# One order of ScalarE's work for every seven-product pair, a split tap, and a later wait for half of the residual

## The chip, the cores and the metric

The kernel runs on one core of one Trainium2 chip. The metric is the device time of one launch in microseconds, as the median of several runs. All matrix products run on TensorE; VectorE, ScalarE and GpSimd prepare operands and empty PSUM; nearly all transfers are issued from SyncE's queue.

## The reference, cut to what matters

One decoder layer for 1024 prompt tokens and 32 sample tokens (8 sequences of 4), in float32. The mixers come first and end in a residual x. The change lies in the feed-forward part that follows:

```python
h2 = rmsnorm(x, norm2_g)
up = h2 @ ffn_up                                        # 1024 -> 2 x 2816
g_ff, u_ff = split(causal_dwconv(up_ext, ffn_conv_w, ffn_conv_b), 2)   # 3 taps
x = x + (silu(g_ff) * u_ff) @ ffn_down                  # 2816 -> 1024
```

The sample tokens have their own two rows of history before them. The tokens stand side by side in the free dimension, 1056 of them; 1072 with the history.

## The kernel before, in words

The 2816 channels are 22 blocks of 128. Block e needs a gate product and an up product. The first four blocks (NPL = 4) are plain products, each split into three float32r passes (high by high, high by rest, rest by high). The other 18 (NST = 18) are called pairs here, pair 0 to pair 17: gate and up weights of a block together form a 2 by 2 scheme of halves, and seven half-size products p0 to p6 replace eight. Each of the seven needs an operand of weights in `slots[0..6]`, as a high part and a remainder.

For each pair k, these engines work:

- GpSimd (`split_pair`, L1223) makes four sums of weights, s1 (L1230), s2 (L1231), s3 (L1236) and s4 (L1241), and seven remainders r0 to r6 (L1211), in the order s1, s2, r0, r1, r2, s3, r3, r4, r5, s4, r6. A remainder r_n needs the high part that ScalarE has cast.
- ScalarE (`cast`, L1606, the operation at L1624) makes the high parts, cast 0 to cast 6. Cast 1 needs s2, cast 3 needs s3, cast 4 needs s1, cast 6 needs s4; 0, 2 and 5 read loaded weights. Cast n of a pair also needs product n of the pair before to be done, for there is one slot.
- TensorE (`strassen`, L2983) runs p0 to p6, 24 matmuls of 264 columns each. p2 also waits until the first bank pair has been copied out (`left_save`, L1654, on ScalarE).
- ScalarE also does `first_half_out` (L1660), the first convolution tap (`first_tap`, L1568: a copy of history at L1577, then the tap at L1585) and the SiLU (`gate_silu`, L1590). VectorE does the two later taps (`later_tap`, L2241, with a small copy at L2248 and two operations at L2250), the emptying of PSUM (`part_out` L2315, `second_half_out` L2323 to L2325) and the product of gate and up (`ffn_product`, L2257 and L2258).

The gate tap `first_tap(.., 0, ..)` in pair k belongs to the block whose last half comes out of p6 of pair k-1; so it waits for VectorE's `second_half_out` of pair k-1. VectorE does that after the up half's later taps of pair k-1, `later_tap(e, 1, ..)`, which stand last in its pair (L2354).

Each engine executes its list in the order in which it is written. ScalarE's list for a pair is `st_pair` (L1662). Before the change it has three forms. In pair 0 its own casts 3 to 6, then casts 0 to 2 of pair 1. In pair 1 its own casts 3 to 6, then all seven casts of pair 2, the last four behind the up half's tap. From pair 2 on all seven casts of the next pair, spread over this pair:

```python
# pair k from 2 on, before
left_save(q);  cast(nxt, 0);  first_tap(gate);  cast(nxt, 1);  cast(nxt, 2)
gate_silu;  first_half_out;  cast(nxt, 3..5);  first_tap(up);  cast(nxt, 6)
```

Pairs 2 to 15 run in a loop of two pairs a turn on ScalarE and VectorE, pairs 2 to 17 on GpSimd and TensorE. Behind the pairs comes the down projection (`down`, L3013): 24 sets of six matmuls for each of 11 groups of two blocks; VectorE adds each set to the residual `x_acc` (`ffn_sums`, L2370). Its weights are split on GpSimd (`split_down`, L1253) and its activations on ScalarE and VectorE (`act_upper`, L1707; `act_lower`, L2356). The residual comes back from memory in two transfers, `ld_x1[0]` and `ld_x1[1]`, of four blocks of 128 channels each.

Of the kernel before, what the change touches and what calls it, by code (L numbers as in the profile page):

```python
# [47 lines left out]
NFF = FF // P  # L48
FH = 2
NPL = 4  # L50
# [122 lines left out]
def decoder_layer(nc, a, o):  # L173
# [452 lines left out]
    ld_s, ld_dn, ld_a, ld_x1 = ([sem(f"{name}{n}") for n in range(2)] for name in ("ld_s", "ld_dn", "ld_a", "ld_x1"))  # L626
# [19 lines left out]
    def pair_of(q, more=0):  # L646

        return q[0] * 2 + (q[1] + more)
# [46 lines left out]
    def down_sets():  # L695

        return [(m, c) for m in range(KD) for c in range(3)]
# [582 lines left out]
    def _(act):  # L1280
        od = Order(act, act_own)
# [64 lines left out]
        for job in jobs_a:  # L1346
            s = job[:2]
# [105 lines left out]
        for c in range(NT + 1):  # L1453
            s = ("ssd", c)
            r = rows_of(c)
            n = c % 2
# [149 lines left out]
        def cast(q, raw, n):  # L1606

            first = isinstance(q[0], int) and pair_of(q) == 0
            gate, up = pair_raw[raw]
            src = (gate[:, 0:KH, :], s_tmp[1][:, :, :], gate[:, KH:KD, :], s3_tmp[:, :, :],  # L1610
                   s_tmp[0][:, :, :], up[:, KH:KD, :], s6_tmp[:, :, :])[n]
            if first and n == 0:
                act.wait_ge(up_full, 2 * NPL - 1)
            elif first and n == 2:
                act.wait_ge(up_full, 2 * NPL)
            elif first and n == 4:
                act.wait_ge(right_split, 6)
            elif not first:
                act.wait_ge(p_full, of(q, 7, n + 1 - 7))
            if n in (0, 2, 5):  # L1620
                act.wait_ge(ld_s[raw], q[0] * 32 + 32)
            else:
                act.wait_ge(s_added, of(q, 4, {1: 2, 3: 3, 4: 1, 6: 4}[n]))
            od.run(sc.activation(slots[n][:, 0, :, :], src, ACT.Copy), s_cast)  # L1624
# [37 lines left out]
        def st_pair(q, nxt=None):  # L1662

            i, s = q
            first = isinstance(i, int) and pair_of(q) == 0
            e = pair_of(q, NPL)
            left_save(q)
            raw = (s + 1) % 2
            if first:
                plain_tap(NPL - 1, 1)  # L1670
                cast(q, s, 3)
                gate_silu(NPL - 1, 2 * NPL - 1)
                for n in range(4, 7):
                    cast(q, s, n)
                first_half_out(q, 2 * NPL - 1)
                cast(nxt, raw, 0)
                first_tap(e, 1, None, (u_read, of(q, 5, 4)), 2 * NPL)
                cast(nxt, raw, 1)
                cast(nxt, raw, 2)
                return  # L1680
            second = isinstance(i, int) and pair_of(q) == 1
            if nxt is not None and not second:
                cast(nxt, raw, 0)
            first_tap(pair_of(q, NPL - 1), 0, None, (u_read, of(q, 5, 0)), of(q, 2, 2 * NPL - 2))
            if second:
                for n in range(3, 6):
                    cast(q, s, n)
            elif nxt is not None:
                cast(nxt, raw, 1)
                cast(nxt, raw, 2)  # L1690
            gate_silu(None, of(q, 2, 2 * NPL))
            first_half_out(q, of(q, 2, 2 * NPL))
            if second:
                cast(q, s, 6)
                for n in range(3):
                    cast(nxt, raw, n)
            elif nxt is not None:
                for n in range(3, 6):
                    cast(nxt, raw, n)
            else:  # L1700
                act_upper(0, 0)
            first_tap(e, 1, None, (u_read, of(q, 5, 4)), of(q, 2, 2 * NPL - 1))
            if nxt is not None:
                for n in range(3 if second else 6, 7):
                    cast(nxt, raw, n)

        def act_upper(i, s):  # L1707

# [8 lines left out]
        od.peel()  # L1717
        st_pair((0, 1), (1, 0))
        with act.Fori(1, NST // 2 - 1) as i:
            od.enter(i, 1, [(s_cast, 14)], times=2)  # L1720
            st_pair((i, 0), (i, 1))
            st_pair((i, 1), (i + 1, 0))
        od.leave(NST // 2 - 2)
# [35 lines left out]
    def _(dve):  # L1759
        od = Order(dve, dve_own)  # L1760
# [480 lines left out]
        def later_tap(e, k, ready, taps=(1, 2)):  # L2241

            blk = ffn_kinds(e)[k][1]
            x, w = ext[k], FE_W - FH
            if 1 in taps:
                dve.wait_ge(cv0_done, ready)
                last = x[:, SEQ:SEQ + 9 * (FH + NQ)].rearrange("p (s n) -> p s n", s=9)[:, :, 0:FH]
                od.run(v.tensor_copy(fstate[:, bass.ds(blk, 1), :].rearrange("p o (s n) -> p (o s) n", s=9), last))  # L2248
            for j in taps:
                od.run(v.scalar_tensor_tensor(cv[k][:, 0:w], x[:, j:j + w], pv[:, bass.ds(blk + (PV_FW + 2 * NFF * j), 1)],  # L2250
                                              cv[k][:, 0:w], ALU.mult, ALU.add), cv_taps if j == FH else None)

        def ffn_product(done):

            dve.wait_ge(silu_done, done)
            (gate, gate_new), (up, up_new) = spaced(cv[0]), spaced(cv[1])
            od.run(v.tensor_tensor(gate, gate, up, ALU.mult))  # L2257
            od.run(v.tensor_tensor(act_n[:, :].rearrange("p (s n) -> p s n", s=NB), gate_new, up_new, ALU.mult), prod_done)  # L2258
# [13 lines left out]
        def quarter_lower(q):  # L2272

            dve.wait_ge(right_upper, q + 4)
            src = x_part(*((0, 0), (1, 0), (1, 1), (0, 1))[q])
            od.run(v.tensor_tensor(hq_lo[q][:, :, :], src, hq_hi[q][:, :, :].bitcast(F32), ALU.subtract),
                   right_split)
# [26 lines left out]
        ffn_product(3)  # L2304
        ffn_tokens(3, 0)
        quarter_lower(Q_B11)
        later_tap(3, 0, 7)
        ffn_tokens(3, 1)
        quarter_lower(Q_B21)
        quarter_lower(Q_T3)  # L2310
# [6 lines left out]
        def second_half_out(q, n, k, add):  # L2317

            dve.wait_ge(p_full, of(q, 7, n + 1))
            x = ext[k]  # L2320
            cut = SEQ - TH - CC
            new = x[:, FH + SEQ:FE_W].rearrange("p (s n) -> p s n", s=NB)[:, :, FH:FH + NQ]
            od.run(v.tensor_tensor(x[:, FH + TH:FH + TH + CC], z_dst(0), add[:, 0:CC], ALU.add))  # L2323
            od.run(v.tensor_tensor(x[:, FH + TH + CC:FH + SEQ], pt[1][:, 0:cut], add[:, CC:CC + cut], ALU.add))
            od.run(v.tensor_tensor(new, pt[1][:, cut:CC].rearrange("p (s n) -> p s n", s=NB),  # L2325
                                   add[:, CC + cut:TH].rearrange("p (s n) -> p s n", s=NB), ALU.add), u_read)

        def st_pair(q, extra=None):

            i, s = q  # L2330
            first = isinstance(i, int) and pair_of(q) == 0
            e = pair_of(q, NPL)
            if not first:
                second_half_out((i, s - 1), 6, 0, u2)
            dve.wait_ge(x_read, of(q, 2, 1))
            part_out(q, 1, by_bank(u2), by_bank(e1))
            if first:
                quarter_lower(Q_B22)
                later_tap(NPL - 1, 1, 2 * NPL, (1,))
            else:  # L2340
                later_tap(pair_of(q, NPL - 1), 0, of(q, 2, 2 * NPL))
            part_out(q, 3, by_bank(u3), by_bank(e1))
            if first:
                later_tap(NPL - 1, 1, None, (2,))
            else:
                ffn_product(pair_of(q, NPL))
            second_half_out(q, 4, 1, u3)
            if first:
                ffn_product(NPL)
            part_out(q, 5, by_bank(ext[1][:, FH:FH + TH]), by_bank(e1))  # L2350
            if extra is not None:
                extra()
            else:
                later_tap(e, 1, of(q, 2, 2 * NPL + 1))  # L2354
# [8 lines left out]
        def ffn_sums(i, s, sets, lo=0, hi=24, last=False):  # L2363

            for n in range(lo, hi):
                m, c = sets[n]
                dve.wait_ge(dn_full, i * 48 + (24 * s + n + 1))
                t0, t1 = sum_tokens(c)
                dst = x_acc[:, m, t0:t1]
                od.run(v.tensor_tensor(dst, dst, sum_bank(n, t1 - t0, last), ALU.add), dn_done)  # L2370
# [9 lines left out]
        st_pair((NST // 2 - 1, 0))  # L2380
        st_pair((NST // 2 - 1, 1), lambda: act_lower(0, 0))
        second_half_out((NST // 2 - 1, 1), 6, 0, u2)
        dve.wait_ge(ld_x1[0], 16)
        dve.wait_ge(ld_x1[1], 16)
        later_tap(NFF - 1, 1, 2 * NFF - 1, (1,))
        ffn_sums(0, 0, down_sets(), 0, 2)
        later_tap(NFF - 1, 1, None, (2,))
        ffn_sums(0, 0, down_sets(), 2, 4)
# [1 line left out]
        ffn_sums(0, 0, down_sets(), 4, 7)  # L2390
        later_tap(NFF - 1, 0, None, (2,))
        ffn_sums(0, 0, down_sets(), 7, 11)
        ffn_product(NFF)
        ffn_sums(0, 0, down_sets(), 11, 15)
        act_lower(0, 1)
# [716 lines left out]
```

## Time and profile before

| what | before |
|---|---|
| median of 3 runs | 1894.92 us (1894.72 to 1897.4) |
| the profiled execution's own time | 1894.7 us |
| its span | 1892.7 us |
| mean granted TensorE clock | 0.987 |
| busy, share of the span | TensorE 95%, VectorE 53%, GpSimd 40%, ScalarE 27% |
| slices 26 to 33 of 40 (the pairs) | GpSimd 8 tenths, VectorE 5 to 7, ScalarE 4 |

The span is the time from the first to the last instruction; 2.0 us of the launch lie outside it. A slice is 47.3 us long. A busy share is a mean over stages with different limits, so the stage of the pairs has to be read by itself: in the timeline of each engine a row has the start in us, the duration in us, the engine, the line of the kernel, the operation, its operands, and in brackets how long the engine had been idle and what ended that. Matmuls overlap one another, so durations of matmuls do not add up.

### The profile page before, as it was taken

Reading aid. Unit: us, or ns where it says so; the run is one execution under the profiler, and the core shown is the slowest. Engines: PE = TensorE matmul, PEld = TensorE weight load, DVE = VectorE, ACT = ScalarE, POOL = GpSimd, SP = SyncE. Lnnn points to the kernel's source line nnn. Section 1 sums busy time; section 2 is a strip of 40 time slices with the busy share of each in tenths; the row PEclk is TensorE's granted clock in tenths of the full one; section 3 lists DMA queues with packets and bytes.
Section 4 is the critical chain, followed back from the end, with each engine's and each line's share of the span. In section 5 each row is a group of like instructions: output and inputs, shape, how many; then the busy total and the mean of one; then the engine's idle time right before and its main releaser. Section 6 shows DMA issues by size and latency. Waiting matters only on the chain.

```text
span 1892.7 us, 31722 instructions
## 1 busy us (share of the span) xinstructions
PE 1805.1 (95%) x11890; PEld 1727.6 (91%) x11890; DVE 1010.3 (53%) x1454; ACT 512.2 (27%) x717; POOL 760.7 (40%) x622
## 2 busy tenths in 40 slices
PE   5889999999999988999999999989999999899998
PEld 4888978888899977999999999979999999799997
DVE  4674244425623335222225369957666667766666
ACT  5201033414321113110112032444444444110012
POOL 2223220012233332333433233588888886333330
PEclk9899999999999998999999999999999999999999
DMA  4121221022222221223224431132222224422302
GB/s 128 46 54 27 58 76 39 12 62 68 62 65 68 69 82 57 79 73 86 65 73 111 125 103 57 61 93 73 79 67 84 73 79 183 169 91 90 108 2 92
DMA packets 167650, 146.09 MB, mean 77 GB/s; under 512 B 14598, under 2 KB 150507, under 8 KB 167526
## 3 DMA queue, kind: packets, MB, share of 16 engines
q1 hardware_dynamic: 163468, 130.73, 23.0%
q10 hardware_dynamic: 4092, 14.13, 2.0%
q8 instruction: 60, 0.98, 0.2%
q14 instruction: 30, 0.25, 0.0%
HBM read 111.59 MB, written 33.21 MB: 77 GB/s over the span
## 4 chain that ended last, share of the span: by engine, by line
PE 66%; POOL 12%; DVE 12%; issue 4%; ACT 2%; DMA 2%; POOLq 0%; ACTq 0%; SPq 0%; DVEq 0%
PE ps L2446 12%; PE ps L2452 11%; PE ps L2449 11%; PE ps L2883 5%; POOL w_lo L1211 3%; POOL w_hi L1211 2%; DVE cv L2250 2%; POOL slot L1211 2%; PE ps L3033 2%; PE pt L3033 2%; PE ps L2655 2%; PE ps L3035 2%; PE ps L3034 2%; PE pt L3035 2%; PE pt L3034 2%
## 5 line engine op out<-in xcount | busy, mean ns | idle before, releaser
L2446 PE MATMUL ps<-h_hi,w_hi 128*128 128x352 f32 x1608 | 363.1, 334 | 11.2 <-POOL w_lo L1078 7.7
L1071 POOL TENSOR_TENSOR mark<-eps 128x1 f32<-128x1 f32 x123 | 39.5, 321 | 827.8 <-PE ps L2452 299.1
L2452 PE MATMUL ps<-h_hi,w_lo 128*128 128x352 f32 x1608 | 349.0, 325 | 0.0
L2449 PE MATMUL ps<-h_lo,w_hi 128*128 128x352 f32 x1608 | 348.7, 325 | 0.0
L2446 PEld LDWEIGHTS ps<-h_hi,w_hi 128*128 128x128 f32 x1608 | 270.6, 191 | 22.6 <-issue 10.9
L2452 PEld LDWEIGHTS ps<-h_hi,w_lo 128*128 128x128 f32 x1608 | 277.5, 189 | 0.0
L2449 PEld LDWEIGHTS ps<-h_lo,w_hi 128*128 128x128 f32 x1608 | 275.9, 190 | 0.0
L1078 POOL TENSOR_TENSOR w_lo<-w_raw,w_hi 128x1024 fp32r<-128x1024 f32 x69 | 179.2, 2596 | 5.5
L2250 DVE SCALAR_TENSOR_TENSOR cv<-ext,pv,cv 128x1072 f32<-128x1072 f32 x88 | 160.4, 1823 | 9.4 <-DVE fstate L2248 2.1
L2370 DVE TENSOR_TENSOR x_acc<-x_acc,ps 128x352 f32<-128x352 f32 (+3 forms) x136 | 70.5, 518 | 43.4 <-PE ps L3035 39.2
L2370 DVE TENSOR_TENSOR x_acc<-x_acc,pt 128x352 f32<-128x352 f32 (+2 forms) x128 | 67.1, 524 | 46.9 <-PE pt L3035 44.2
L1504 ACT ACTIVATE sg<-ps 128x1056 f32<-128x1056 f32 x16 | 16.9, 1054 | 212.2 <-PE ps L2452 212.2
L1077 POOL CAST w_hi<-w_raw 128x1024 fp32r<-128x1024 f32 x69 | 72.6, 1053 | 0.0
L1211 POOL TENSOR_TENSOR w_lo<-s_tmp,w_lo 128x512 fp32r<-128x512 f32 x36 | 62.6, 1739 | 18.4 <-ACT w_lo L1624 15.7
L3003 PE MATMUL ps<-hq_hi,w_hi 128*128 128x264 f32 x288 | 60.6, 292 | 9.4 <-ACT cst L1654 7.6
L1585 ACT ACTIVATE cv<-ext,pv 128x1072 f32<-128x1072 f32 x44 | 56.6, 1286 | 40.4 <-DVE ext L2238 12.1
L1714 ACT ACTIVATE hq_hi<-act_in 128x2112 fp32r<-128x2112 f32 x11 | 21.7, 1973 | 166.2 <-PE pt L3035 166.1
L1211 POOL TENSOR_TENSOR slot<-s_tmp,slot 128x512 fp32r<-128x512 f32 x36 | 53.2, 1477 | 16.5 <-ACT slot L1624 13.8
L3006 PE MATMUL ps<-hq_lo,w_hi 128*128 128x264 f32 x288 | 59.6, 289 | 0.0
L3009 PE MATMUL ps<-hq_hi,w_hi 128*128 128x264 f32 x288 | 59.6, 289 | 0.0
L3033 PE MATMUL ps<-hq_hi,w_hi 128*128 128x352 f32 (+3 forms) x152 | 49.9, 328 | 6.8 <-DVE x_acc L2370 6.3
L3003 PEld LDWEIGHTS ps<-hq_hi,w_hi 128*128 128x128 f32 x288 | 45.6, 192 | 10.9 <-ACT cst L1654 8.6
(444 smaller groups left out, 3939.4 us busy)
## 6 DMA issues: line engine op xcount, KB each, us to landing
w_raw<-in_w_in SPq DMA_DIRECT2D x52, 512.0 KB, 4.2
w_raw<-in_ffn_up SPq DMA_DIRECT2D x26, 512.0 KB, 4.7
act_in<-act_dram SPq DMA_DIRECT2D x11, 1056.0 KB, 5.1
act_dram<-cv SPq DMA_DIRECT2D x22, 512.0 KB, 2.7
y_all<-in_ffn_up SPq DMA_DIRECT2D x18, 512.0 KB, 4.6
gates_dram<-y_all ACTq DMA_DIRECT2D x16, 528.0 KB, 2.7
cst<-gates_dram SPq DMA_DIRECT2D x16, 528.0 KB, 3.7
w_raw<-in_ffn_down SPq DMA_DIRECT2D x12, 512.0 KB, 4.1
```

What stands on the lines that cost most here:

```text
L1078: od.run(g.tensor_tensor(lo, raw, hi.bitcast(F32), ALU.subtract), w_split)
L1211: od.run(g.tensor_tensor(lo, src, hi.bitcast(F32), ALU.subtract), a_split)
L2250: od.run(v.scalar_tensor_tensor(cv[k][:, 0:w], x[:, j:j + w], pv[:, bass.ds(blk + (PV_FW + 2 * NFF * j), 1)], cv[k][:, 0:w], ALU.mult, ALU ...
L2370: od.run(v.tensor_tensor(dst, dst, sum_bank(n, t1 - t0, last), ALU.add), dn_done)
L2446: mm(dst[:, c, 0:CH], f_hi[n][:, k, :], h_hi[:, k, tok], start=k == 0, stop=False)
L2449: mm(dst[:, c, 0:CH], f_hi[n][:, k, :], h_lo[:, k, tok], start=False, stop=False)
L2452: last = mm(dst[:, c, 0:CH], f_lo[n][:, k, :], h_hi[:, k, tok], start=False, stop=k == KD - 1)
L2883: last = mm(dst[:, c, 0:CH], w[q % 2][:, k, :], y[:, 2 * q + k, c * CH:(c + 1) * CH], start=k == 0 and n == 0, stop=k == 1 and n == 2)
L3003: mm(dst(c), hi[:, k, :], right_hi[:, k, c * CC:(c + 1) * CC], start=start and k == 0, stop=False, skip_group_check=True)
L3033: mm(dst, w[:, m, :], act_hi[s][:, k, tok], start=k == 0, stop=False)
L3034: mm(dst, w[:, m, :], act_lo[s][:, k, tok], start=False, stop=False)
L3035: last = mm(dst, w_rest[:, m, :], act_hi[s][:, k, tok], start=False, stop=k == 1)
```

## The change

From pair 1 on ScalarE's list has one form: casts 3 to 6 of a pair stand in the pair itself, and casts 0 to 2 of the next pair behind them. In the order written:

```python
left_save(q);  cast(q, 3);  first_tap(gate);  cast(q, 4);  cast(q, 5)
gate_silu;  first_half_out;  cast(q, 6);  cast(nxt, 0..2);  first_tap(up)
```

The last pair has no next one and does `act_upper(0, 0)` in the place of the three casts. On VectorE, the two later taps of the last plain gate (block 3) are parted: the first stays, the second moves into pair 0, behind `part_out(q, 1)`. Behind the pairs, the first later tap of the last up half stands before the wait for the residual, and the wait for its second transfer moves behind the first eleven sums.

```diff
-            second = isinstance(i, int) and pair_of(q) == 1
-            if nxt is not None and not second:
-                cast(nxt, raw, 0)
+            cast(q, s, 3)
             first_tap(pair_of(q, NPL - 1), 0, None, (u_read, of(q, 5, 0)), of(q, 2, 2 * NPL - 2))
-            if second:
-                for n in range(3, 6):
-                    cast(q, s, n)
-            elif nxt is not None:
-                cast(nxt, raw, 1)
-                cast(nxt, raw, 2)
+            cast(q, s, 4)
+            cast(q, s, 5)
             gate_silu(None, of(q, 2, 2 * NPL))
             first_half_out(q, of(q, 2, 2 * NPL))
-            if second:
-                cast(q, s, 6)
+            cast(q, s, 6)
+            if nxt is not None:
                 for n in range(3):
                     cast(nxt, raw, n)
-            elif nxt is not None:
-                for n in range(3, 6):
-                    cast(nxt, raw, n)
             else:
                 act_upper(0, 0)
             first_tap(e, 1, None, (u_read, of(q, 5, 4)), of(q, 2, 2 * NPL - 1))
-            if nxt is not None:
-                for n in range(3 if second else 6, 7):
-                    cast(nxt, raw, n)
...
-            od.enter(i, 1, [(s_cast, 14)], times=2)
+            od.enter(i, 1, times=2)
...
-        later_tap(3, 0, 7)
+        later_tap(3, 0, 7, (1,))
...
             if first:
+                later_tap(NPL - 1, 0, None, (2,))
                 quarter_lower(Q_B22)
...
+        later_tap(NFF - 1, 1, 2 * NFF - 1, (1,))
         dve.wait_ge(ld_x1[0], 16)
-        dve.wait_ge(ld_x1[1], 16)
-        later_tap(NFF - 1, 1, 2 * NFF - 1, (1,))
...
         ffn_sums(0, 0, down_sets(), 7, 11)
+        dve.wait_ge(ld_x1[1], 16)
         ffn_product(NFF)
```

## Rows read from the trace of the kernel before

**Rows 1.** Windows: busy time of each engine (instructions), PEclk, DMA share, GB/s.

```profile
core 0: us, PE busy (x) PEld busy (x) DVE busy (x) ACT busy (x) POOL busy (x), PEclk, DMA share, GB/s
...
1272.90:1279.00 6.10, 6.03 (x28) 6.03 (x29) 3.54 (x4) 3.12 (x6) 5.63 (x5) 0.51 0.62 173
...
1402.00:1423.00 21.00, 21.00 (x174) 21.00 (x173) 14.03 (x18) 9.82 (x15) 18.00 (x12) 1.00 0.25 77
```

**Rows 2.** Timeline of GpSimd, two pairs of the loop: start, duration, what, idle before.

```profile
1399.85 1.29 POOL L1230 TENSOR_TENSOR s_tmp<-y_all 128x512 f32<-128x512 f32 x1
...
1402.67 2.37 POOL L1211 TENSOR_TENSOR w_hi<-y_all,w_hi 128x512 fp32r<-128x512 f32 x1 [0.16 <-POOL s_tmp L1231]
...
1407.50 2.22 POOL L1211 TENSOR_TENSOR w_hi<-y_all,w_hi 128x512 fp32r<-128x512 f32 x1 [0.16 <-POOL w_lo L1211]
...
1411.83 1.29 POOL L1211 TENSOR_TENSOR w_lo<-s_tmp,w_lo 128x512 fp32r<-128x512 f32 x1 [0.74 <-ACT w_lo L1624]
...
1421.16 1.30 POOL L1230 TENSOR_TENSOR s_tmp<-w_raw 128x512 f32<-128x512 f32 x1 [0.49 <-POOL slot L1211]
...
1441.89 1.29 POOL L1230 TENSOR_TENSOR s_tmp<-y_all 128x512 f32<-128x512 f32 x1
```

**Rows 3.** Timeline of VectorE in the same pairs.

```profile
1402.56 1.34 DVE L2250 SCALAR_TENSOR_TENSOR cv<-ext,pv,cv 128x1072 f32<-128x1072 f32 x1 [0.15 <-DVE fstate L2248]
...
1404.04 2.14 DVE L2250 SCALAR_TENSOR_TENSOR cv<-ext,pv,cv 128x1072 f32<-128x1072 f32 x1
...
1407.34 1.23 DVE L2257 TENSOR_TENSOR cv<-cv 128x1024 f32<-128x1024 f32 x1 [0.34 <-ACT cv L1590]
```

**Rows 4.** Timelines of pair 2: GpSimd, VectorE, ScalarE, TensorE.

```profile
1256.91 1.30 POOL L1231 TENSOR_TENSOR s_tmp<-s_tmp,w_raw 128x512 f32<-128x512 f32 x1
...
1262.73 2.13 POOL L1236 TENSOR_TENSOR s_tmp<-w_raw 128x512 f32<-128x512 f32 x1 [0.16 <-POOL w_hi L1211]
1265.69 1.44 POOL L1211 TENSOR_TENSOR w_lo<-s_tmp,w_lo 128x512 fp32r<-128x512 f32 x1 [0.83 <-ACT w_lo L1624]
...
1261.51 4.49 DVE L2250 SCALAR_TENSOR_TENSOR cv<-ext,pv,cv 128x1072 f32<-128x1072 f32 x2
...
1267.12 0.19 DVE L2325 TENSOR_TENSOR ext<-pt,cst 128x32 f32<-128x32 f32 x1
...
1272.31 0.61 ACT L1654 ACTIVATE cst<-ps 128x528 f32<-128x528 f32 x1 [0.26 <-ACT slot L1624]
...
1272.97 0.59 PE L3003 MATMUL ps<-hq_hi,w_hi 128*128 128x264 f32 x1 [6.73 <-ACT cst L1654]
```

**Rows 5.** Timeline of ScalarE in the loop.

```profile
1296.84 1.29 ACT L1585 ACTIVATE cv<-ext,pv 128x1072 f32<-128x1072 f32 x1 [1.57 <-DVE ext L2325]
...
1406.21 1.10 ACT L1590 ACTIVATE cv<-cv 128x1072 f32<-128x1072 f32 x1 [2.23 <-DVE cv L2250]
...
1433.89 0.63 ACT L1624 ACTIVATE slot<-w_raw 128x512 fp32r<-128x512 f32 x1 [0.17 <-ACT slot L1624]
...
1435.28 1.29 ACT L1585 ACTIVATE cv<-ext,pv 128x1072 f32<-128x1072 f32 x1 [0.32 <-ACT ext L1577]
```

**Rows 6.** Timelines of pair 0: VectorE, GpSimd.

```profile
1217.69 5.38 DVE L2276 TENSOR_TENSOR hq_lo<-y_all,hq_hi 128x2112 fp32r<-128x2112 f32 x2
...
1220.77 3.45 POOL L1211 TENSOR_TENSOR w_lo<-s_tmp,w_lo 128x512 fp32r<-128x512 f32 x1 [2.31 <-ACT w_lo L1624]
```

**Rows 7.** Timelines behind the pairs: GpSimd, TensorE, VectorE.

```profile
1589.09 1.04 POOL L1265 CAST w_hi<-w_raw 128x1024 fp32r<-128x1024 f32 x1
1590.21 2.41 POOL L1266 TENSOR_TENSOR w_lo<-w_raw,w_hi 128x1024 fp32r<-128x1024 f32 x1
...
1604.46 0.43 PE L3033 MATMUL ps<-hq_hi,w_hi 128*128 128x352 f32 x1
...
1611.48 0.43 PE L3033 MATMUL ps<-hq_hi,w_hi 128*128 128x352 f32 x1 [2.91 <-DVE x_acc L2370]
...
1609.33 0.17 DVE L2248 COPY fstate<-ext 128x18 f32<-128x18 f32 x1 [3.79 <-DMA x_acc<-x_dram]
...
1610.90 1.08 DVE L2370 TENSOR_TENSOR x_acc<-x_acc,ps 128x352 f32<-128x352 f32 x2
```

## The prediction, made before the change was run

> **What bounds the kernel now.** The change touches the stage of the pairs, some 390 us from 1212 on, and the first 30 us behind it. I read the windows first, a pair at a time, then the timelines of GpSimd, VectorE and ScalarE against each other, then TensorE's waits. In the loop TensorE is busy in 21.00 of 21.00 us, and GpSimd in 18.00 [rows 1]. TensorE seems to be the bound. GpSimd's timeline says that it is only just so: s1 of one pair begins at 1399.85 and s1 of the second pair after it at 1441.89, so a pair takes 21.02 us there too, and between its operations there is idle time of 0.16 us, 0.74 us where it waits for a cast, and 0.49 us (0.41 more than at s1 of the other pair of a turn) at the loop's edge [rows 2]. Whatever adds a wait to GpSimd's list makes the pair longer.
>
> Where do 18 us come from, with eleven operations of 1.29 us (14.2)? VectorE and GpSimd exclude each other. A later tap starts at 1402.56 and takes 1.34; r0 starts at 1402.67, takes 2.37, and so ends 1.14 after the tap. The next tap starts at 1404.04, takes 2.14, and ends 1.14 after r0. The product of gate and up runs 1.23 from 1407.34; r2, started at 1407.50, ends 1.15 after it [rows 2, 3]. Who starts second waits for the whole of the first and ends some 1.15 later. So it was for each such overlap that I looked at; operations that read PSUM (the halves, L2315 to L2325) showed no such effect.
>
> One stall stands out: in pair 2 TensorE sits idle for 6.73 us, until `left_save`, which ScalarE reaches only behind cast 6 at 1272.31 [rows 4]. Afterwards the granted clock is 0.51 for 6.1 us, the lower of the two levels (1.2 GHz) [rows 1].
>
> **The one order, pair 2.** `left_save` now stands ahead of all four casts, so the 6.73 us go. What is late next is GpSimd: from the stall on TensorE has eaten its lead, and this order gives none back.
>
> **The one order, a pair in the steady state.** I walk one pair in the new list, from T = 0 at the end of its s2, with the durations of the rows. ScalarE, held at cast 1 by s2, does casts 1 and 2, then the up tap of the pair before: a cast 0.63 with 0.17 behind it; from a cast's start to the end of the tap behind it 2.68 (1433.89 to 1436.57) [rows 5]. End: 3.5. VectorE's copy and two taps follow and exclude r2's end and s3: they end at 7.8, s3 at 6.6, r3 runs from 7.5 to 8.9. The start of pair 2 before has this very order up to there, and shows it: s2 ends at 1258.21, s3 6.65 later, the taps 7.79 later, r3 starts at 7.48 and ends at 8.92 [rows 4].
>
> From here the list is new. Before, r4 followed r3 at once, since casts 3 to 5 stood together. Now the gate tap stands between cast 3 and cast 4, and it waits for `second_half_out`, behind the up taps on VectorE: its last part ends 9.10 after s2 in pair 2 [rows 4]. ScalarE's gate tap then runs from about 9.3 to 10.6, cast 4 from 10.75 to 11.4. GpSimd, through with r3 at 8.9, stands for 2.5 us. Meanwhile VectorE has started the first gate tap at 11.1. So r4 (from 11.5) waits for it and ends at 13.5, the second tap at 14.65, r5 at 15.8. The SiLU (1.10, [rows 5]) fits between the second tap and 15.8, and then the product and s4 want to start within 0.07 us of each other.
>
> If s4 is first: s4 ends at 17.15, cast 6 at 17.85, r6 (behind the product) at 19.35, s1 and s2 at 22.1. If the product is first: it ends at 17.0, s4 at 18.2, cast 6 at 18.9, r6 at 20.25, s2 at 23.0. Half of 0.41 for the loop's edge comes on top: 22.3 or 23.2 us a pair, where 21.02 were. The product is the earlier by the rows' gaps (0.03 behind a SiLU, 0.07 behind an operation of GpSimd), so I take 23.0 and keep both ends. TensorE follows GpSimd and idles some 2 us a pair.
>
> The Trainium skill (SBUF — State Buffer, "Who interferes with whom") says that whoever starts first holds the shared ports for the whole instruction. The rows above agree; strictly by that rule the 0.07 us decide every pair, and the result would be the 23.2 end, not a mixture.
>
> **The parted tap.** In pair 0 VectorE reaches `ffn_tokens` one tap (1.34) earlier, and p1 starts that much earlier. But the two `quarter_lower` behind it (5.38 for both, [rows 6]) now meet s3 as well, which waits for the whole first one; r3, which was 3.45 long behind the second one [rows 6], still ends at about 1224.0. The SiLU of block 3, and cast 4 behind it in ScalarE's list, now wait for the second tap: it takes its turn behind r3, ends at about 1225.1, cast 4 at 1227.0, and r4 ends at 1228.65 behind the next `quarter_lower`. That is 1.1 later than before, for r4 and, through GpSimd's list, for everything to s2 of pair 1. Bounds: a gain of 1.3 where no exclusion occurs, a loss of 2.5. I take +1.1. In pair 1 the gate tap between casts 3 and 4 costs +0.3 more. So s2 of pair 2 ends at 1258.2 + 1.4 = 1259.6.
>
> **The later wait.** VectorE was held 3.79 us by the second transfer before its tap at 1609.33; its first sum came at 1610.90, and TensorE waited 2.91 for it [rows 7]. With the change the tap goes ahead and only the first transfer, issued long before, is waited for. Alone this is worth up to 3.8 us, since VectorE's list of taps and sums is then the bound until about 1634. But it needs TensorE to be there.
>
> **The end of the pairs.** GpSimd had long been through with pair 17 and had split the first down weights under its products. Now r6 of pair 17 ends 20.2 after T, and the split follows: twice (1.04 + 2.41 + gaps = 3.6) [rows 7], 0.3 ahead of it, and 1 to 2 us for `act_lower` on VectorE in the way: done at T + 29.3 (28.5 to 30). The down products start there. They took 1.0 us a set before (four from 1604.46 to 1608.6, where the wait of 2.91 begins [rows 7]), so VectorE's first sum comes at T + 30.3. The list from the first sum on is the same as before.
>
> **The sum.** First sum at 1259.6 + 15 x 23.0 + 30.3 = 1634.9, against 1610.90: +24.0 us. The profiled execution took 1894.7, the median of the runs is 1894.92: the forecast is 1919. With 22.3 a pair and 29.5 behind it: +12.8, 1907.5. With 23.2 and 30.5: +27.2, 1922.
>
> **The rivals.** 1. The cover holds: cast 4 comes before r3 is through, GpSimd keeps its 21.0 us a pair, the stall in pair 2 and the hold at the residual go. Then the first sum comes at about 1259.6 + 315 + 28.5 = 1603, 7.8 earlier: 1887, faster. For it: the loop before holds 21.0 with three casts in a row, and the sums and remainders themselves are the same. Against: the tap's 2.7 us can't fit under a remainder of 1.3. It would hold where the gate tap ended within 1.3 us after cast 3, and decides for "faster" from 21.5 us a pair on downward. 2. The gate tap is not held by `second_half_out` but follows cast 3 directly: cast 4 ends at 10.2 and not at 11.4, a pair takes some 21.9, first sum +7.5, 1902. For it: only VectorE's order holds it. Against: pair 2 shows that end at 9.10, past cast 3. 3. The clock: TensorE's idle time of 1 to 2 us a pair lets the granted clock fall. An episode as in rows 1 costs about 3 us (6.1 at half speed); with 2.1 us a pair to spare, 0.9 a pair remains: 1932. Against: the clock in the loop is 1.00 and only the stall of 6.73 went with a fall.
>
> **How the numbers follow.** Forecast 0.70, rival 1 0.13, rival 2 0.10, rival 3 0.07. A measurement of this kernel can tell about 0.2%, 3.8 us, from no change. Faster by more: 0.12, out of rival 1. Within it: 0.05, the fast edge of rival 2 and the slow one of rival 1. Slower: 0.83. The range is 1891 to 1928: the forecast with both orders and 4 to 6 us on either side for the first pairs and the end, rival 2 whole; rival 1 and most of rival 3 are left out, 0.19.
>
> **What would show it.** In the trace after: s1 to s1 over two pairs at about 46 us (42.04 before); r4 on GpSimd idle some 2.5 us for a cast at L1624; that cast behind a tap at L1585 which was released by L2325; no wait of TensorE of 6 us in pair 2; TensorE waiting for GpSimd once or twice a pair; an idle TensorE for 4 to 6 us between the last p6 and the first down matmul, ended by L1266. The prediction is wrong if r4 starts straight behind r3, or if s1 to s1 stays at 42.

## The result, and the profile after

The change makes the kernel slower: 1920.7 us (median of 4 runs, 1914.07 to 1924.14) against 1894.82 for the kernel before (4 runs on the same chip), a ratio of 1.0142 with a 95% interval of 1.0121 to 1.0164. Forecast were 1919 us, in a range of 1891 to 1928. The profiled execution, the slowest of the four, took 1924.14 us; its span is 1922.3 and the mean granted clock 0.987. In the code after, lines behind the change have moved up: L2250, L2325, L2257, L2370 and L3003 of before are L2238, L2313, L2245, L2359 and L2992 now, while L1211, L1585, L1590, L1624 and L1654 are where they were.

The windows of after, one of about a pair and one of two pairs (columns as in [rows 1]):

```profile
1400.00:1423.00 23.00, 20.64 (x164) 20.02 (x163) 14.01 (x17) 9.77 (x14) 17.64 (x12) 1.00 0.23 68
1446.00:1492.00 46.00, 41.98 (x334) 40.74 (x333) 28.02 (x34) 19.54 (x28) 35.61 (x22) 1.00 0.23 69
```

TensorE was busy in all of the 21.00 us of [rows 1]; now 4.02 of 46.00 us are idle, about 2 a pair, and still the granted clock is 1.00. The timeline of GpSimd in after, the counterpart of [rows 2], shows where the time is (s1, r3, r4, r5 and s4 of one pair, and s1 of the second pair after it):

```profile
1469.00 1.29 POOL L1230 TENSOR_TENSOR s_tmp<-y_all 128x512 f32<-128x512 f32 x1
...
1479.03 1.55 POOL L1211 TENSOR_TENSOR w_lo<-s_tmp,w_lo 128x512 fp32r<-128x512 f32 x1 [0.74 <-ACT w_lo L1624]
1483.08 2.04 POOL L1211 TENSOR_TENSOR slot<-s_tmp,slot 128x512 fp32r<-128x512 f32 x1 [2.50 <-ACT slot L1624]
1485.28 2.14 POOL L1211 TENSOR_TENSOR slot<-y_all,slot 128x512 fp32r<-128x512 f32 x1 [0.16 <-POOL slot L1211]
1487.50 2.30 POOL L1241 TENSOR_TENSOR s_tmp<-y_all,s_tmp 128x512 f32<-128x512 f32 x1
...
1515.60 1.28 POOL L1230 TENSOR_TENSOR s_tmp<-y_all 128x512 f32<-128x512 f32 x1
```

From s1 (1469.00) to the second s1 after it (1515.60) are 46.60 us, 23.30 a pair, where 42.04 were. r3 ends at 1480.58, and r4 stands for 2.50 us until cast 4 has come. Then r4, r5 and s4 each run beside an operation of VectorE and take 2.04, 2.14 and 2.30 in the place of 1.29. Such stretched operations are not more than before, they have moved: before, they were r0, r1, r2 and s4, now they are s3, r4, r5 and s4. GpSimd was busy for 36.32 us in the 42.00 from 1400 to 1442 before, and is for 35.61 in the 46.00 of the window above. What a pair has gained in length is r4's wait.

ScalarE in the same pair, with the gate tap, cast 4 and the SiLU:

```profile
1480.90 1.29 ACT L1585 ACTIVATE cv<-ext,pv 128x1072 f32<-128x1072 f32 x1 [1.60 <-DVE ext L2313]
1482.37 0.63 ACT L1624 ACTIVATE slot<-s_tmp 128x512 fp32r<-128x512 f32 x1 [0.18 <-PE ps L2998]
...
1486.29 1.10 ACT L1590 ACTIVATE cv<-cv 128x1072 f32<-128x1072 f32 x1 [2.49 <-DVE cv L2238]
```

And VectorE in the same pair:

```profile
1480.45 0.19 DVE L2313 TENSOR_TENSOR ext<-pt,cst 128x32 f32<-128x32 f32 x1
...
1482.65 3.61 DVE L2238 SCALAR_TENSOR_TENSOR cv<-ext,pv,cv 128x1072 f32<-128x1072 f32 x2
...
1487.42 1.23 DVE L2245 TENSOR_TENSOR cv<-cv 128x1024 f32<-128x1024 f32 x1 [0.34 <-ACT cv L1590]
1488.68 1.16 DVE L2246 TENSOR_TENSOR act_n<-cv 128x32 f32<-128x32 f32 x1
```

The three timelines are one chain. The gate tap waits 1.60 us for the last part of `second_half_out` (ends 1480.64), cast 4 stands behind that tap, r4 behind cast 4; meanwhile VectorE's two gate taps have started at 1482.65 and exclude r4 and r5; the SiLU waits for these taps, the product for the SiLU; the product begins at 1487.42, 0.08 us before s4, and s4 takes 2.30.

What ended the waits of TensorE in after, from 1212 to 1640 (us in all, times, longest):

```profile
PE ps L2992 <- POOL w_hi L1211: 18.6, 15, 1.8
PE pt L2992 <- POOL slot L1211: 13.0, 23, 1.4
```

TensorE now waits for GpSimd's remainders: 38 times in 18 pairs for those shown, never longer than 1.8, and once, for 1.3, for one in `w_lo`. The stall of 6.73 us for `left_save` in pair 2 [rows 4] is gone.

### The profile page after: what moved, and what is told of

It is laid out like the page before. It is cut to its first block, busy times and chain, and to the rows that moved or that the text cites. A ratio compares the mean times of both kernels' runs of the same rounds, so it can differ in the third digit from the quotient of the medians.

```text
span 1922.3 us, 31714 instructions
## 1 busy us (share of the span) xinstructions
PE 1812.9 (94%) x11890; PEld 1728.5 (90%) x11890; DVE 1009.5 (53%) x1454; ACT 512.6 (27%) x717; POOL 763.7 (40%) x622
## 4 chain that ended last, share of the span: by engine, by line
PE 63%; POOL 13%; DVE 13%; issue 8%; ACT 2%; DMA 1%; POOLq 1%; ACTq 0%; SPq 0%; DVEq 0%
PE ps L2435 12%; PE ps L2438 11%; PE ps L2441 11%; PE ps L2872 5%; POOL slot L1211 3%; POOL w_lo L1211 2%; PE ps L3022 2%; POOL s_tmp L1241 2%; PE ps L2644 2%; PE ps L3024 2%; PE ps L3023 2%; DVE cv L2238 2%; PE pt L3022 2%; PE pt L3024 2%; PE pt L3023 2%
## 5 line engine op out<-in xcount | busy, mean ns | idle before, releaser
L2238 DVE SCALAR_TENSOR_TENSOR cv<-ext,pv,cv 128x1072 f32<-128x1072 f32 x88 | 155.1, 1762 | 9.4 <-DVE fstate L2236 2.0
L2359 DVE TENSOR_TENSOR x_acc<-x_acc,ps 128x352 f32<-128x352 f32 (+3 forms) x136 | 70.5, 518 | 45.1 <-PE ps L3024 40.9
L2359 DVE TENSOR_TENSOR x_acc<-x_acc,pt 128x352 f32<-128x352 f32 (+2 forms) x128 | 67.1, 524 | 47.3 <-PE pt L3024 44.6
L1211 POOL TENSOR_TENSOR slot<-s_tmp,slot 128x512 fp32r<-128x512 f32 x36 | 60.2, 1672 | 59.4 <-ACT slot L1624 59.4
L2992 PE MATMUL ps<-hq_hi,w_hi 128*128 128x264 f32 x288 | 60.3, 290 | 18.6 <-POOL w_hi L1211 18.6
L1585 ACT ACTIVATE cv<-ext,pv 128x1072 f32<-128x1072 f32 x44 | 56.6, 1287 | 60.4 <-DVE ext L2313 31.5
L2236 DVE COPY fstate<-ext 128x18 f32 (+1 forms) x44 | 7.6, 173 | 110.9 <-ACT cv L1585 110.6
L2992 PEld LDWEIGHTS ps<-hq_hi,w_hi 128*128 128x128 f32 x288 | 44.6, 189 | 21.9 <-issue 19.6
L1211 POOL TENSOR_TENSOR w_lo<-s_tmp,w_lo 128x512 fp32r<-128x512 f32 x36 | 52.5, 1458 | 16.5 <-ACT w_lo L1624 13.8
```

Source lines behind the costliest of these rows:

```text
L1211: od.run(g.tensor_tensor(lo, src, hi.bitcast(F32), ALU.subtract), a_split)
L2992: mm(dst(c), hi[:, k, :], right_hi[:, k, c * CC:(c + 1) * CC], start=start and k == 0, stop=False, skip_group_check=True)
```

## The experiments

Ratios are against the kernel before, run on the same chip beside each group: 1893.73 us for the first four, 1891.52 for the last four (medians). A ratio is taken from all runs of both kernels and is not the quotient of the two medians.

**The new order alone.** The kernel of before with the change's ScalarE list and nothing else of it.

```diff
 # before, plus from the change only:
-  left_save; cast(nxt,0); first_tap(gate); cast(nxt,1..2); gate_silu; first_half_out; cast(nxt,3..5); first_tap(up); cast(nxt,6)
+  left_save; cast(q,3); first_tap(gate); cast(q,4..5); gate_silu; first_half_out; cast(q,6); cast(nxt,0..2); first_tap(up)
```

> The change's ScalarE order alone; VectorE's list as before. Theory (cast 4 behind the gate tap, that behind second_half_out, lengthens GpSimd's cycle): s1 to s1 over two pairs of the loop at 46.6 us as in the full change (42.04 before), TensorE without the 6.7 us stall in pair 2, and 1915 to 1923 us, within 4 us of the full change. Rival (the parted tap or the later wait carries the loss): 42 us over two pairs and a time at or below 1895 us.

Measured: 1921.7 us, ratio 1.015 (1.0117 to 1.0182). GpSimd in this kernel:

```profile
1399.54 1.29 POOL L1230 TENSOR_TENSOR s_tmp<-w_raw 128x512 f32<-128x512 f32 x1 [0.49 <-POOL slot L1211]
...
1413.93 2.09 POOL L1211 TENSOR_TENSOR slot<-s_tmp,slot 128x512 fp32r<-128x512 f32 x1 [2.83 <-ACT slot L1624]
...
1446.10 1.28 POOL L1230 TENSOR_TENSOR s_tmp<-w_raw 128x512 f32<-128x512 f32 x1 [0.49 <-POOL slot L1211]
```

46.56 us for two pairs, with the same wait of r4 (2.83; in after it is 2.50 and 2.84 in turn). The order alone has the whole loss; the other two parts of the change neither add to it nor take from it beyond the spread of the runs.

**The parted tap alone.**

```diff
-        later_tap(3, 0, 7)
+        later_tap(3, 0, 7, (1,))
...
             if first:
+                later_tap(NPL - 1, 0, None, (2,))
                 quarter_lower(Q_B22)
```

> The parted tap alone on the kernel before. Theory: r4 of pair 0 ends about 1 us later relative to r1 of pair 0 (18.8 us behind r1's start before), the loop stays at 42.04 us over two pairs, time 1894 to 1897 us, no difference that can be told. Rival (the tap ahead of ffn_tokens holds TensorE, so its move gains): 1893 us or less.

Measured: 1892.53 us, ratio 0.9999 (0.998 to 1.0018). r1 and r4 of pair 0 on GpSimd:

```profile
1203.95 1.30 POOL L1211 TENSOR_TENSOR w_lo<-s_tmp,w_lo 128x512 fp32r<-128x512 f32 x1
...
1222.09 1.51 POOL L1211 TENSOR_TENSOR slot<-s_tmp,slot 128x512 fp32r<-128x512 f32 x1 [3.13 <-ACT slot L1624]
```

r4 waits 3.13 us for cast 4, which now stands behind the moved tap, and ends 19.65 after the start of r1; before it was 18.84. In pair 1, r3 then waits 2.85 for its cast, where it waited 1.32, and s2 of pair 2 ends 51.83 after the start of r1 of pair 0, where it was 49.46. The delays of 0.8 and 2.4 us are there in the trace, but single runs of the kernel before lie between 1886.65 and 1901.39, so the times can't show them. They show no gain either, though the median lies under the rival's 1893: the kernel before has 1893.73 in this group.

**The later wait alone.**

```diff
-        dve.wait_ge(ld_x1[0], 16)
-        dve.wait_ge(ld_x1[1], 16)
         later_tap(NFF - 1, 1, 2 * NFF - 1, (1,))
+        dve.wait_ge(ld_x1[0], 16)
         ffn_sums(0, 0, down_sets(), 0, 2)
...
         ffn_sums(0, 0, down_sets(), 7, 11)
+        dve.wait_ge(ld_x1[1], 16)
         ffn_product(NFF)
```

> The later wait alone on the kernel before: VectorE's first sum waits for the first residual transfer only. Theory: the 3.8 us idle of VectorE and the 2.9 us wait of TensorE at the first sums go, the sums start 3.8 us earlier and the end comes 3 to 4 us earlier: 1891 us. Rival (another transfer or the GpSimd split of the second group takes its place): less than 1 us, 1894 to 1895 us.

Measured: 1888.64 us, ratio 0.9975 (0.9956 to 0.9995), 5 us less. Behind the pairs, VectorE and then TensorE (line numbers of before):

```profile
1603.94 1.33 DVE L2250 SCALAR_TENSOR_TENSOR cv<-ext,pv,cv 128x1072 f32<-128x1072 f32 x1
1605.31 1.07 DVE L2370 TENSOR_TENSOR x_acc<-x_acc,ps 128x352 f32<-128x352 f32 x2
```

```profile
1611.05 0.43 PE L3033 MATMUL ps<-hq_hi,w_hi 128*128 128x352 f32 x1 [0.49 <-DVE x_acc L2370]
```

The tap and the first sum follow `second_half_out` without a wait. The first sum starts at 1605.31 instead of 1610.90, of which 1.84 is an earlier arrival at this stage (the last remainder of the pairs on GpSimd starts at 1585.38, and at 1587.22 before): 3.75 us are the change's, the whole hold of 3.79 [rows 7]. TensorE's wait of 2.91 [rows 7] is 0.49.

**Casts together, and cast 6 ahead of the SiLU.** The change in all its parts, but r4, r5 and r6 get their high parts early.

```diff
             cast(q, s, 3)
-            first_tap(gate)
             cast(q, s, 4)
             cast(q, s, 5)
+            first_tap(gate)
+            cast(q, s, 6)
             gate_silu(None, of(q, 2, 2 * NPL))
             first_half_out(q, of(q, 2, 2 * NPL))
-            cast(q, s, 6)
```

> The full change with casts 4 and 5 ahead of the gate tap and cast 6 ahead of the SiLU. Theory: r4 follows r3 at once, r6 no longer waits for taps and SiLU, GpSimd's cycle falls to about 20.4 us and TensorE sets the pace: 41.5 to 42.2 us over two pairs, no stall in pair 2, no wait for the residual, the first down sum about 10 us earlier than before, 1884 us. Rival (the new order costs through something else, the later left_save of pair k or the plain number of ScalarE operations in the pair): still 44 us or more over two pairs, 1905 us or more.

Measured: 1875.56 us, ratio 0.9911 (0.9888 to 0.9934). It is faster than both kernels. Its window of about two pairs, and its GpSimd:

```profile
1395.00:1437.00 42.00, 42.00 (x346) 42.00 (x345) 29.13 (x35) 20.04 (x29) 34.58 (x23) 1.00 0.25 76
```

```profile
1397.73 2.30 POOL L1230 TENSOR_TENSOR s_tmp<-y_all 128x512 f32<-128x512 f32 x1
...
1410.75 1.29 POOL L1211 TENSOR_TENSOR slot<-s_tmp,slot 128x512 fp32r<-128x512 f32 x1 [0.16 <-POOL w_lo L1211]
...
1438.84 2.31 POOL L1230 TENSOR_TENSOR s_tmp<-y_all 128x512 f32<-128x512 f32 x1
```

r4 follows r3 after 0.16 us and two pairs take 41.11. That is less than the 42.04 of before, where [rows 1] show TensorE busy in the whole of a window. No wait of TensorE remains between 1300 and 1550 in this kernel: 20.56 us for the 168 matmuls of a pair is its own pace. Before, a pair took 0.46 us longer, and the window of [rows 1] doesn't show why, since it lies between two waits that come once each in a turn of two pairs:

```profile
1432.12 0.51 PE L3003 MATMUL pt<-hq_hi,slot 128*128 128x264 f32 x2 [0.17 <-DVE ext L2325]
...
1441.39 0.51 PE L3003 MATMUL ps<-hq_hi,w_hi 128*128 128x264 f32 x2 [0.21 <-ACT cst L1654]
```

p6 waits for `second_half_out`, p2 for `left_save`. Around them the starts of the matmuls lie about 0.42 and 0.46 us further apart than elsewhere, which is nearly all of the 0.93 of a turn; from 1400 to 1442 TensorE is busy in 41.62 of 42.00 us. That is the miss of the expectation (1884): it had taken about 21 us a pair (41.5 to 42.2 for two) for the floor.

**Casts together alone.** As above, but cast 6 stays behind the SiLU.

```diff
             cast(q, s, 3)
-            first_tap(gate)
             cast(q, s, 4)
             cast(q, s, 5)
+            first_tap(gate)
             gate_silu(None, of(q, 2, 2 * NPL))
```

> The full change with casts 4 and 5 ahead of the gate tap; cast 6 stays behind the SiLU. Theory: r4 follows r3 at once, but r6 then waits for cast 6, which waits for the gate taps and the SiLU: s2 to s2 22.1 to 22.3 us, 44.4 us over two pairs of the loop (46.6 in the full change), r6 idle 2 us or more ahead of it, about 1907 us. Rival (the place of cast 4 is the whole loss): 42 us over two pairs or less, 1885 us or less.

Measured: 1906.43 us, ratio 1.0078 (1.0049 to 1.0106); two pairs take 44.43 us (s3 at 1395.91 to s3 at 1440.34). GpSimd's r4 and r6, and ScalarE's SiLU:

```profile
1400.49 1.29 POOL L1211 TENSOR_TENSOR slot<-s_tmp,slot 128x512 fp32r<-128x512 f32 x1 [0.16 <-ACT slot L1624]
...
1409.37 1.29 POOL L1211 TENSOR_TENSOR slot<-s_tmp,slot 128x512 fp32r<-128x512 f32 x1 [3.86 <-ACT slot L1624]
```

```profile
1406.67 1.10 ACT L1590 ACTIVATE cv<-cv 128x1072 f32<-128x1072 f32 x1 [4.33 <-DVE cv L2238]
```

The wait has moved from r4 to r6: cast 6 is behind a SiLU that waits 4.33 us for VectorE's taps.

**Cast 6 early alone.** The change's order, with only cast 6 put ahead of the SiLU.

```diff
             cast(q, s, 3)
             first_tap(gate)
             cast(q, s, 4)
             cast(q, s, 5)
+            cast(q, s, 6)
             gate_silu(None, of(q, 2, 2 * NPL))
             first_half_out(q, of(q, 2, 2 * NPL))
-            cast(q, s, 6)
```

> The full change with cast 6 ahead of the SiLU; the gate tap stays between casts 3 and 4. Theory: r4 still waits about 2.5 us, s4 is then not held by the product of gate and up, which follows the SiLU behind cast 6: 44.0 to 45.5 us over two pairs, 1905 to 1915 us. Rival (the place of cast 6 is the whole loss): 42 us over two pairs or less, 1885 us or less. Second rival (cast 4 alone counts): 46.6 us as in the full change.

Measured: 1920.78 us, ratio 1.0137 (1.01 to 1.0174), a miss: no gain over the change's own order. s1 of three pairs on GpSimd, and r4 of the first of them:

```profile
1398.39 1.76 POOL L1230 TENSOR_TENSOR s_tmp<-w_raw 128x512 f32<-128x512 f32 x1 [0.49 <-POOL slot L1211]
...
1413.24 2.09 POOL L1211 TENSOR_TENSOR slot<-s_tmp,slot 128x512 fp32r<-128x512 f32 x1 [2.70 <-ACT slot L1624]
...
1421.10 2.15 POOL L1230 TENSOR_TENSOR s_tmp<-y_all 128x512 f32<-128x512 f32 x1
...
1445.08 1.76 POOL L1230 TENSOR_TENSOR s_tmp<-w_raw 128x512 f32<-128x512 f32 x1 [0.49 <-POOL slot L1211]
```

The pairs take 22.71 and 23.98 us. The way that the walk behind the expectation had left out is this, in ScalarE, VectorE and TensorE of the first pair:

```profile
1395.90 0.63 ACT L1624 ACTIVATE slot<-s_tmp 128x512 fp32r<-128x512 f32 x1 [5.35 <-POOL s_tmp L1241]
...
1407.74 0.61 ACT L1654 ACTIVATE cst<-ps 128x528 f32<-128x528 f32 x1 [2.73 <-PE ps L2998]
```

```profile
1397.78 1.23 DVE L2245 TENSOR_TENSOR cv<-cv 128x1024 f32<-128x1024 f32 x1 [2.72 <-ACT cv L1590]
```

```profile
1401.47 0.51 PE L2992 MATMUL pt<-hq_hi,slot 128*128 128x264 f32 x2 [1.29 <-DVE ext L2313]
```

The SiLU now stands behind cast 6, which waits for s4; the product waits 2.72 for the SiLU; a part of `second_half_out` stands behind the product on VectorE, and TensorE's p6 waits for that part; so the next pair's products come later, `left_save` waits 2.73 for them, and cast 3 stands behind it. What r6 gained is lost at r3 and r4 of the next pair, through TensorE, and at s1, which now runs beside the product and takes 1.76 and 2.15 in the place of 1.29. The two pairs' 46.69 us are those of the second rival, but that cast 4 alone counts is not borne out: with casts 4 and 5 early it was still 44.43, and only with cast 6 early as well 41.11. On top of this TensorE's clock falls in some pairs:

```profile
1400.00:1406.00 6.00, 4.71 (x39) 4.53 (x38) 2.63 (x7) 2.77 (x4) 5.28 (x6) 1.00 0.80 246
...
1424.00:1430.00 6.00, 5.44 (x32) 5.44 (x33) 2.91 (x5) 2.76 (x4) 5.45 (x5) 0.72 0.66 198
```

These are windows behind p6's wait in the two pairs: after a wait of 1.29 us the clock is 1.00, after one of 2.27 (before 1424.56) it is 0.72 in the mean of the window, with 0.50 in its deepest 1.5 us. Five of this kernel's pairs have such a fall, behind waits of 1.92 to 2.30 us; five other waits, of 1.92 to 2.40, have none behind them. The other pairs that begin with the same kind of row as that of 1421.10 and have no fall take 23.13 us, and those with a fall 23.98 to 24.05, so a fall costs up to 0.92 and the five at most 4.6 of the 1920.78 us. Without them the kernel would still be slower than expected.

**Without the parted tap.** The order of casts together and cast 6 ahead, with the last plain gate's taps as before.

```diff
 # the faster order, and:
-        later_tap(3, 0, 7, (1,))
+        later_tap(3, 0, 7)
...
-                later_tap(NPL - 1, 0, None, (2,))
```

> The fourth experiment's kernel with the last plain gate's taps together again, as before. Theory: r4 of pair 0 ends 0.8 us earlier, TensorE sets the pace behind it, 1874 to 1876 us, no difference that can be told from the fourth experiment (1875.6 us). Rival (the parted tap is worth its 1.3 us at TensorE): 1877 us or more.

Measured: 1873.48 us, ratio 0.9913 (0.9884 to 0.9943), and 41.12 us for two pairs. Against the 0.9911 of the same order with the parted tap this is no difference that the runs can tell; the parted tap is worth nothing measurable in either order.

**Short gate taps.** The change in all its parts, with the two later gate taps of pairs 1 to 17 on 64 columns only; the rest of the gate's convolution is left out.

```diff
-        def later_tap(e, k, ready, taps=(1, 2)):
+        def later_tap(e, k, ready, taps=(1, 2), cols=None):
...
-            x, w = ext[k], FE_W - FH
+            x, w = ext[k], cols or FE_W - FH
...
-                later_tap(pair_of(q, NPL - 1), 0, of(q, 2, 2 * NPL))
+                later_tap(pair_of(q, NPL - 1), 0, of(q, 2, 2 * NPL), cols=64)
```

> The full change with VectorE's two later gate taps of the pairs 1 to 17 on 64 of 1070 columns only; the rest of the gate's convolution is left out, so its time is that of less work on VectorE. ScalarE's order is untouched. Theory (VectorE and GpSimd exclude each other): r4 still waits 2 to 2.8 us for cast 4, but r4 and r5 take 1.3 us instead of 2.1 where no tap is in their way, and the SiLU is early: 42.6 us over two pairs, 1889 us. Rival (the order alone is the loss and the exclusion costs nothing): 46 us over two pairs.

Measured: 1888.04 us, ratio 0.9974 (0.9953 to 0.9995). GpSimd's r3, r4, r5, and the r3 two pairs on:

```profile
1394.35 1.54 POOL L1211 TENSOR_TENSOR w_lo<-s_tmp,w_lo 128x512 fp32r<-128x512 f32 x1 [0.74 <-ACT w_lo L1624]
1398.73 1.30 POOL L1211 TENSOR_TENSOR slot<-s_tmp,slot 128x512 fp32r<-128x512 f32 x1 [2.84 <-ACT slot L1624]
1400.19 1.30 POOL L1211 TENSOR_TENSOR slot<-w_raw,slot 128x512 fp32r<-128x512 f32 x1 [0.16 <-POOL slot L1211]
...
1436.88 1.54 POOL L1211 TENSOR_TENSOR w_lo<-s_tmp,w_lo 128x512 fp32r<-128x512 f32 x1 [0.74 <-ACT w_lo L1624]
```

r4 still waits, 2.84 us, but r4 and r5 take 1.30 each, and two pairs take 42.53 us. Of the 46.60 us, 4.07 hang on the two gate taps that stand beside r4 and r5 and ahead of the SiLU. That is what these taps cost in this order, 2.0 us a pair. It doesn't make them the cause of the loss: before, the same gate taps stood beside r0, which took 2.37 [rows 2], and r1, which took 2.14, so their price was paid there too, and r4's wait is what came on top. The kernel before with short gate taps was not run.

## Why the prediction was right, point by point

The sum can be followed in the trace of after. Here is GpSimd at the terms' ends, r1 of pair 0, r4 of pair 0, s2 of pair 2, s2 of pair 17 and the split of the first down weights:

```profile
1211.54 1.30 POOL L1211 TENSOR_TENSOR w_lo<-s_tmp,w_lo 128x512 fp32r<-128x512 f32 x1
...
1229.68 1.51 POOL L1211 TENSOR_TENSOR slot<-s_tmp,slot 128x512 fp32r<-128x512 f32 x1 [3.13 <-ACT slot L1624]
...
1260.78 1.29 POOL L1231 TENSOR_TENSOR s_tmp<-s_tmp,w_raw 128x512 f32<-128x512 f32 x1
...
1608.63 1.30 POOL L1231 TENSOR_TENSOR s_tmp<-s_tmp,y_all 128x512 f32<-128x512 f32 x1
...
1635.09 3.25 POOL L1266 TENSOR_TENSOR w_lo<-w_raw,w_hi 128x1024 fp32r<-128x1024 f32 x1
```

The same r1 of pair 0 in the kernel before, ahead of all changed code:

```profile
1208.75 1.30 POOL L1211 TENSOR_TENSOR w_lo<-s_tmp,w_lo 128x512 fp32r<-128x512 f32 x1
```

And TensorE's first down matmul and VectorE's first sum of after:

```profile
1638.43 0.63 PE L3022 MATMUL ps<-hq_hi,w_hi 128*128 128x352 f32 x1 [5.11 <-issue]
```

```profile
1640.67 0.52 DVE L2359 TENSOR_TENSOR x_acc<-x_acc,ps 128x352 f32<-128x352 f32 x1 [1.21 <-PE ps L3024]
```

Last, s4 on GpSimd and the product on VectorE in pair 16, the first behind the loop of ScalarE and VectorE:

```profile
1603.68 1.29 POOL L1241 TENSOR_TENSOR s_tmp<-w_raw,s_tmp 128x512 f32<-128x512 f32 x1
```

```profile
1603.76 2.30 DVE L2245 TENSOR_TENSOR cv<-cv 128x1024 f32<-128x1024 f32 x1 [0.56 <-ACT cv L1590]
```

The profiled execution of after came into the stage 2.79 us later than that of before (1211.54 against 1208.75), which no part of the change accounts for. With this taken off, term by term:

| term | predicted | measured |
|---|---|---|
| s2 of pair 2 ends | 1259.6 | 1262.07 - 2.79 = 1259.28 |
| 15 pairs | 15 x 23.0 = 345.0 | 1609.93 - 1262.07 = 347.86, 23.19 a pair |
| from there to the first sum | 30.3 | 1640.67 - 1609.93 = 30.74 |
| first sum | 1634.9 | 1637.88 |
| first sum to end of the span | 281.8 [rows 7] | 1922.3 - 1640.67 = 281.6 |

The terms add up to the predicted sum; the 5.1 us between 1919 and the profiled 1924.14 are the 2.79 and the 2.9 of the loop, with the small ones against them. The mechanism of the loop, which makes the loss, was right. In three terms, though, errors cancel, as the points below say. And the lower end of the range, 1891, is not reached by the 4 to 6 us that the prediction names for it, from 1907.5; it is about the time of no change.

- **The steady state** was right in its mechanism: r4 behind cast 4, behind the gate tap, behind `second_half_out`, 2.50 us against the 2.5 of the walk (2.84 in the other pair of a turn); the taps on r4 and r5; the SiLU between. The fork at the end was decided for the product in every pair of the loop (2 to 15), by 0.05 to 0.08 us. So the 23.2 end held there: these 14 pairs take 23.29 each (s1 at 1259.41 to s1 at 1585.46), and the 23.0, a mixture, was 0.3 too low. By the Trainium skill (SBUF — State Buffer, "Who interferes with whom"), the first to start has the ports for the whole instruction, and strictly by that 23.2 was to be taken; the 23.29 of the loop agree within 0.1. In pairs 16 and 17, behind the loop, s4 began first, by 0.08 and 0.05 us. Pair 16 takes 21.82 (1585.46 to 1607.28), near the 22.1 of the walk with s4 first and no loop's edge. So the mean of the 15 pairs came out at 23.19, and the term is 2.9 us too low and not 4.4; that the mixture came so near is luck.
- **The first pairs**: r4's wait of 3.13 us behind the moved tap was foreseen. s2 of pair 2 came 1.07 us later against r1 of pair 0 than before, where 1.4 was predicted, 1.1 for the tap in pair 0 and 0.3 for the order in pair 1. r4 of pair 0 is 0.81 late, which fits the first part. But by the same measure, up to s2 of pair 2, the order alone is 1.28 late and the tap alone 2.37, so the parts don't add up as the prediction has them, and that the sum came near is in part luck.
- **Pair 2**: the stall of 6.73 us went, and gave nothing, since GpSimd was the bound from then on.
- **The end**: TensorE's gap behind the last p6 was 5.11 (4 to 6 predicted). The split of the down weights ends at 1638.34, and the first down matmul starts 0.09 later, though the profile calls this wait "issue". That is 28.41 behind s2 of pair 17, where 29.3 was taken: with s4 first, r6 of pair 17 ended at 18.98 and not at 20.2. But the first sum came 2.33 behind the split and not 1.0, for the granted clock, 1.00 up to TensorE's gap, was 0.50 from 1638.40 to 1641.50. The two errors nearly cancel: that the 30.3 came out as 30.74 is luck.
- **The later wait** gave nothing in the changed kernel, as predicted: its first sum waited for TensorE (1.21), not for the residual, and the order alone, without it, took the same time. Alone it is worth 3.75 us in the trace, against the bound of 3.8 in the prediction, and 5 by the medians, whose interval (0.9956 to 0.9995, 8.3 to 0.9 us) takes that in.
- **Rival 1** fell with r4's wait, but its mechanism is real: with casts 3 to 5 together and cast 6 ahead of the SiLU, GpSimd keeps up and the time is 1875.56. It was priced at 1887; 7 of the 11 us between are 15 pairs by the 0.46 us that TensorE had been off its own pace before; the prediction kept the 21.0 a pair, having read TensorE as full from a window between two waits.
- **Rival 2** fell: the gate tap waited 1.60 for `second_half_out`.
- **Rival 3**, the clock, stayed away in the loop of after (1.00), where TensorE's longest wait for GpSimd was 1.4 us. The mechanism exists, though: it came once at the end, behind the gap of 5.11, and with cast 6 early alone in five pairs.

What stays open: the order of the product and s4 decides between 22.3 and 23.2 us a pair in the walk. Pairs 16 and 17 have it the other way round, but there, behind the loop, other steps follow each other faster as well (cast 4 starts 0.03 behind the tap and not 0.18), and no run turned that order round alone. Why some waits of TensorE of about 2 us in the kernel with cast 6 early were followed by a fall of the clock and others were not wasn't tried either.

## What to carry to other kernels

When a step moves within an engine's list, walk one period of all engines from each in-order list and ask, for each step that moves, who waits for what stands behind it: here a tap that waits for VectorE was put ahead of a cast that GpSimd needs, and 2.3 us a pair were lost with no operation added. Undoing one of two bad places can give a part or nothing (44.43 and 46.69 us for two pairs, of 46.60) where undoing both gives 41.11, since the wait moves to the next place in the same list. A window in which an engine is busy all the time says nothing of what stands beside it: take whole turns of the loop (41.62 of 42.00 us here), and count the instructions against the shortest period that a variant without waits reaches (168 matmuls in 20.56 us, 21.02 before).

## What the runs showed of the hardware

- VectorE's small operations are excluded as well. L2246 in after, 128x32 with both inputs in SBUF, the memory that GpSimd's operations read, takes 1.16 us at 1488.68: it starts just behind the product, s4 has its turn, and both end at 1489.8. L2313, of the same size but with one input from PSUM, takes 0.19. By the Trainium skill (SBUF — State Buffer, "Who interferes with whom") a VectorE instruction with two such inputs contends with a GpSimd instruction that reads that memory, and one with at most one such input, outside the two-port modes, does not; the two durations agree.
- When both have work, the two engines take turns: in all overlaps looked at, the one that waited came next, and a waiting operation of 1.29 us ended 1.15 us after the other's end, so its beginning is not lost.
- In the kernel with cast 6 early the clock fell for 3 to 4 us, to 0.50 (the 1.2 GHz level), behind single waits of TensorE of 1.92 to 2.30 us, but not behind others of 1.92 to 2.40. In after it did not fall behind waits of up to 1.8 us for GpSimd, and was 0.50 from 1638.40 to 1641.50, behind the gap of 5.11.
